# Two routed-expert stages rank their experts and use 96 and 32 slot columns for three pairs; a third stage gathers in halves

## The chip, the cores and the metric

The program runs on one core of a Trainium2 chip. The metric is the time of one execution in microseconds (us) on that core; three runs of the kernel before give a median of 3031.14 us (3026.56 to 3033.29). The engines work in parallel and meet at semaphores: PE is TensorE (matmuls; PEld is its weight load), DVE is VectorE, ACT is ScalarE, POOL is GpSimd, SP is SyncE, which here issues most of the DMAs.

## The reference

Two transformer blocks over 512 tokens of width 1024, in float32. The first block is a mixer followed by an expert-choice feed-forward layer: 16 experts of hidden width 1024, each taking its 64 best tokens. The second block has two layers (a retention and attention mixer, then a latent-attention and gated-linear mixer), each followed by a routed feed-forward layer:

```
g_idx = argmax(x @ w_grp + b_grp)                 # one of 4 groups
top_l, top_e = top_k(logits of that group's 8 experts, 2)
eid = g_idx * 8 + top_e                           # 2 of 32 experts for each token
hdn = silu(xb @ w_gate[e]) * (xb @ w_up[e])       # 1024 -> 512
y   = (hdn @ w_down[e]) * gate                    # 512 -> 1024, added into the token's row
```

512 tokens make 1024 choices over 32 experts, 32 for each on average, but nothing evens them out. An expert must serve every token that chose it. Evaluated on its inputs, the reference's router gives these counts. First routed layer: experts 27, 17 and 23 have 80, 78 and 77 tokens, the next 60, and the three emptiest (7, 10 and 9) have 5, 9 and 10. Second routed layer: the fullest have 60, 52 and 44 tokens, the emptiest 11, 14 and 17, and none is above 64.

## The kernel before

The work is a chain of stages with a barrier between them. Weights stream through a ring of six 2 MB buffers. SP issues each load when the buffer that it goes into has been freed: PE counts `weights_used` up after its last matmul on an expert's load.

`expert_stage` (the first block's experts) takes the 16 experts in 8 pairs. The 128 columns of the array hold two strips of 64 slots, one for each expert of the pair. PE does for each pair: the gate matmuls (L1691), then the scatter of the pair before (L1718, one-hot times results; DVE adds each of its 8 blocks into the token rows at L1539), then a wait until all 8 are added, the up matmuls, the gather of the next pair's rows by one-hot matmuls into banks 0 and 1 (L1669, 96 matmuls), the transposes of the hidden rows (L1735), the transposes of the next pair's gated one-hot into bank 0 (L1677) once ACT has read the gathered rows out of banks 0 and 1 (L1593, 8 instructions), and the down matmuls (L1706).

`token_stage` (the second block's experts, run twice, for layers 0 and 1) takes 32 experts in 16 pairs, experts 2x and 2x+1 as pair x, each with 64 slots in its own strip of 64 columns. It has two buffers more than the ring (eight in all), so loads run ahead. For each pair PE does gate and up matmuls (L1962, 2 x 8 steps of two matmuls, one for each strip), the gather of the next pair (L1951), four transposes (L1990), and the down matmuls (L1973, 8 steps of two). Each float32 matmul shows as two records. DVE makes the one-hots for the next pair (L1885, L1888); at the start of the stage it also works out where each token's result row lies (`rows_of_choices`, L2863 to L2880). ACT evacuates, and SP stores 128 rows for each pair. The last store is issued by ACT (L1931).

`extra_slots` follows. Each expert with more than 64 tokens takes another turn with another 64 slots, called a lap: its three loads come again, and gather, gate and up (L2453), transposes and down (L2464) run alone. The number of laps is read from the counts on the chip; with none the stage is skipped by a branch. `combine_and_norm` then fetches two result rows for each token by indirect DMA (L2505, on POOL).

Of the kernel before, what the change touches and what calls it, by code (L numbers as in the profile page):

```python
# [10 lines left out]

# [5 lines left out]
P = 128  # L17
# [30 lines left out]
MORE = 2  # L48
WIDE = RING + MORE


# [1376 lines left out]
def expert_stage(m, w, E, first_load, src, posg, X, iota, affine, ends, values, cols, xT):  # L1428
# [24 lines left out]
    with stage(m) as (sem, sb):  # L1453
# [36 lines left out]
        with nc.Block() as block:  # L1490
# [23 lines left out]
            def _(dve):  # L1514
                def onehots(x):


                    wait(dve, onehot_turned, x)
                    wait(dve, onehot_ready, x)
# [67 lines left out]
            def _(act):  # L1587
# [45 lines left out]
                def keep(t):  # L1633
                    act.wait_ge(m.weights_used, last + t + 1)
                    act.activation(dv[:, t, :], B[6 + t % 2][:, :], ACT.Copy).then_inc(kept, 1)

                inputs(0)
                turned(0, 0)
                run(act, pair)
# [14 lines left out]
            def _(pe):  # L1654
# [6 lines left out]

                def gather(x):
                    pe.wait_ge(onehot_ready, x + 1)
                    wait(pe, onehot_T_ready, x)
                    for c in range(NC):
# [6 lines left out]
                    mm.then_inc(gathered, 1)  # L1672

                def turn_onehot(x):
                    pe.wait_ge(input_ready, x + 1)
                    for t in range(NT):
# [3 lines left out]
                def into_hidden(x, part):  # L1680
# [3 lines left out]
                    for l in range(per):  # L1684
                        ws = [slot(x, part * third + 2 * l + e) for e in range(2)]
                        for c in range(chunks):
                            dc = l * chunks + c
                            for b in range(NB):
                                for e in range(2):
                                    rows = slice(e * SLOTS, (e + 1) * SLOTS)  # L1690
                                    mm = pe.matmul(B[2 + 2 * part + b][rows, :], xe[:, dc, rows], ws[e][:, c, b * COLS:(b + 1) * COLS],  # L1691
                                                   start=(dc == 0), stop=(dc == NC - 1))
                                    if c == chunks - 1 and b == NB - 1:
                                        mm.then_inc(m.weights_used, 1)

# [25 lines left out]
                def pair(x, parity):  # L1721
# [40 lines left out]

                gather(0)
                turn_onehot(0)
                run(pe, pair)
                scatter(pairs - 1, 1)
# [11 lines left out]
def token_stage(m, w, E, first_load, R, out_rows, first_lap, more, i):  # L1778
# [24 lines left out]
    with stage(m) as (sem, sb):  # L1803
# [6 lines left out]
        hT = sb("hidden_T", [P, NF, P])  # L1810
        ye = sb("expert_out", [P, D])
        Q = [sb("choice_slot", [P, NT, 2]), sb("choice_far", [P, NT, 2]), sb("choice_prod", [P, NT, 2, E]), sb("lap_step", [P, laps]),
             sb("laps_of", [P, E, laps]), sb("laps_before", [P, E + 1]), sb("own_laps", [P, E]),
             sb("laps_ended", [1, MOST_LAPS, E]), sb("lap_owner", [1, MOST_LAPS])]
        choice_order, laps_known = sem("choice_order", "laps_known")
        (slots_copied, onehot_ready, gathered, input_ready) = sem(
# [21 lines left out]
        with nc.Block() as block:  # L1838
            @block.sync
            def _(sp):  # L1840
                m.load_until(sp, first_load + RING)

                def issue(g, r, q):

                    k, x = loads * r + q, r if isinstance(g, int) else 4 * g + r
                    sp.wait_ge(m.weights_used, (k if isinstance(g, int) else 4 * loads * g + k) + (base - WIDE + 1))
                    src_w, chunks, cols = pair_loads(wg, wu, wd, x)[q][1]
                    dst, arrived, _ = home(k, chunks, cols)
                    sp.dma_start(dst, src_w).then_inc(arrived, 16)

# [5 lines left out]

                for q in range(MORE, loads):
                    issue(0, 1, q)
                store(0)
                with sp.Fori(0, (pairs - 4) // 4) as g:  # L1860
                    for r in range(2, 6):
                        for q in range(loads):
                            issue(g, r, q)
                        store(4 * g + (r - 1))
                for r in range(pairs - 2, pairs):
                    for q in range(loads):
                        issue(0, r, q)
                    store(r - 1)
# [10 lines left out]
            def _(dve):  # L1879
                def onehots(x):  # L1880

                    wait(dve, gathered, x)
                    at = slice(2 * x, 2 * x + 2) if isinstance(x, int) else bass.ds(2 * x, 2)
                    wait(dve, onehot_ready, x)
                    dve.tensor_copy(at_pair[:, :, :], pos[:, at, :]).then_inc(slots_copied, 1)  # L1885
                    dve.wait_ge(slots_copied, x + 1)
                    for t in range(NT):
                        ins = dve.tensor_tensor(oh[:, t, :, :], lane, at_pair[:, :, t:t + 1].to_broadcast([P, 2, SLOTS]), ALU.is_equal)  # L1888
                    ins.then_inc(onehot_ready, 1)
# [10 lines left out]
                onehots(0)  # L1900
                rows_of_choices(dve, Order(dve, choice_order), laps_known, E, R, Q)
                run(dve, pair)

# [30 lines left out]
            def _(pe):  # L1934
# [9 lines left out]
                def gather(x):  # L1944
# [9 lines left out]
                    mm.then_inc(gathered, 1)  # L1954

                def into_hidden(g, r, part):

                    ws = [slot(g, r, part * third + e) for e in range(2)]
                    for c in range(NC):
                        for e in range(2):  # L1960
                            rows = slice(e * SLOTS, (e + 1) * SLOTS)
                            mm = pe.matmul(B[2 + 2 * part][rows, :], xe[:, c, rows], ws[e][:, c, :],  # L1962
                                           start=(c == 0), stop=(c == NC - 1))
                            if c == NC - 1:
                                mm.then_inc(m.weights_used, 1)

                def down(g, r):
                    ws = [slot(g, r, 2 * third + e) for e in range(2)]
                    for c in range(NF):
                        for b in range(2):  # L1970
                            for e in range(2):
                                rows = slice(e * SLOTS, (e + 1) * SLOTS)
                                mm = pe.matmul(B[6 + b][rows, :], hT[:, c, rows], ws[e][:, c, b * COLS:(b + 1) * COLS],  # L1973
                                               start=(c == 0), stop=(c == NF - 1))
                                if c == NF - 1 and b == 1:
                                    mm.then_inc(m.weights_used, 1)
# [879 lines left out]

def rows_of_choices(dve, order, laps_known, E, R, Q):

# [11 lines left out]
    dve.tensor_tensor(ended[:, :, :], over(before[0:1, 1:E + 1], MOST_LAPS), R.lane[0:1, 0:MOST_LAPS].unsqueeze(2).to_broadcast([1, MOST_LAPS, E]), ALU.is_lt)  # L2870
    order.then(dve.scalar_tensor_tensor(own[:, :], R.lane[:, 0:E], -1.0, before[:, 0:E], ALU.mult, ALU.add))
    order.then(dve.tensor_scalar(own[:, :], own[:, :], float(SLOTS), float(E * SLOTS), ALU.mult, ALU.add))
# [3 lines left out]
    order.then(dve.scalar_tensor_tensor(slot[:, :, :], R.best[:, :, :], float(SLOTS), slot[:, :, :], ALU.mult, ALU.add))  # L2876
    dve.tensor_copy(count[:, 0:1], before[0:1, E:E + 1]).then_inc(laps_known, 1)
# [1227 lines left out]
```

## Time and profile before

| what | value |
|---|---|
| median of 3 runs | 3031.14 us (3026.56 to 3033.29) |
| profiled execution | 3035.76 us, its span 3034.0 us |
| busy share of the span | PE 86%, DVE 29%, ACT 21%, POOL 8% |
| HBM read | 727.07 MB, 248 GB/s over the span |
| first block's experts | about 631 to 1130 us |
| token stage, layer 0 and layer 1 | 1534 to 2016 us, 2506 to 2989 us |

The profile comes from one execution. Its page cuts the span into 40 slices of 75.85 us; a digit is a busy share in tenths. In the groups, "128*64" is the part of the array that a matmul uses (rows*columns), and the busy time of a group is the union of its records, so two matmuls that run side by side count once. Matmul ends are modelled: the starts are the firmer numbers.

### The profile page before, as it was taken

The numbers are of one execution on the slowest core, as the hardware profiler recorded it, in microseconds if no ns is written. First come the engines' busy times: TensorE is split into PE (matmuls) and PEld (weight loads), VectorE is DVE, ScalarE is ACT, GpSimd is POOL, SyncE is SP. The second block draws the span as 40 slices with busy tenths as digits, with TensorE's granted clock in tenths as the row PEclk, the third lists the DMA queues.
The fourth block names the chain that finished last, engine by engine and source line by source line (L and its number), as shares of the span: only waits on it lengthen the run. The fifth ranks groups of instructions, "written<-read, shape, count | busy, mean of one in ns | idle before, by whom it ended". The sixth has DMA issues, their size and how long they took to land. (4 is left out here: it accounts for less than half of the span.)

```text
span 3034.0 us, 42491 instructions
## 1 busy us (share of the span) xinstructions
PE 2606.5 (86%) x17577; PEld 1352.2 (45%) x17577; DVE 879.1 (29%) x1831; ACT 623.0 (21%) x1213; POOL 238.5 (8%) x213
## 2 busy tenths in 40 slices
PE   6997787869999999998889989974998889988983
PEld 3544686433334334445454444432346644434441
DVE  2664573331121121456430000003333651000002
ACT  4412442310001011333111101102223321110112
POOL 0100443100000000001100000001001320000001
PEclk8998898879999999999989999997999889999997
DMA  8231202549999983001569999994303227999996
GB/s 316 84 136 59 72 4 82 192 186 418 417 415 413 399 340 122 22 1 56 188 265 424 429 428 429 428 382 168 105 1 132 76 96 296 429 427 427 427 428 242
DMA packets 109843, 755.43 MB, mean 249 GB/s; under 512 B 20980, under 2 KB 24416, under 8 KB 70768
## 3 DMA queue, kind: packets, MB, share of 16 engines
q1 hardware_dynamic: 106224, 738.38, 59.6%
q0 software_dynamic: 2592, 12.58, 1.1%
q8 instruction: 125, 2.05, 0.3%
q10 hardware_dynamic: 864, 2.10, 0.2%
q14 instruction: 38, 0.31, 0.0%
HBM read 727.07 MB, written 25.97 MB: 248 GB/s over the span
## 5 line engine op out<-in xcount | busy, mean ns | idle before, releaser
L1962 PE MATMUL bank<-ring,expert_in 128*64 128x512 f32 x1536 | 343.5, 602 | 21.8 <-DMA ring<-in_moe_w_up_dram 18.7
L1897 DVE TENSOR_TENSOR hidden<-silu_gate,bank 128x512 f32<-128x512 f32 x32 | 33.7, 1054 | 736.9 <-PE bank L1962 736.9
L1691 PE MATMUL bank<-ring,expert_in 128*64 128x512 f32 x1024 | 224.8, 597 | 8.2 <-DVE home L1539 5.5
L1962 PEld LDWEIGHTS bank<-ring,expert_in 128*64 128x64 f32 x1536 | 121.2, 139 | 238.0 <-issue 235.3
L1973 PE MATMUL bank<-ring,hidden_T 128*64 128x512 f32 x768 | 170.1, 595 | 31.8 <-ACT hidden_T L1921 31.8
L1951 PEld LDWEIGHTS bank<-onehot,x_part 128*128 128x128 bf16 x3072 | 175.3, 99 | 31.4 <-issue 24.3
L1951 PE MATMUL bank<-onehot,x_part 128*128 128x128 bf16 x3072 | 180.8, 221 | 6.8 <-DVE onehot L1888 6.8
L1691 PEld LDWEIGHTS bank<-ring,expert_in 128*64 128x64 f32 x1024 | 73.4, 138 | 157.3 <-issue 141.6
L1706 PE MATMUL bank<-ring,hidden_T 128*64 128x512 f32 x512 | 122.3, 639 | 3.6 <-ACT hidden_T L1614 3.6
L2688 PE MATMUL bank<-ring,home 128*128 128x512 f32 x256 | 118.6, 625 | 6.3 <-PEq L194 6.3
L610 PE MATMUL bank<-home,ring 128*128 128x512 f32 (+1 forms) x320 | 113.9, 515 | 7.6 <-PEq L194 7.6
L2990 PE MATMUL bank<-x_cols,ring 128*128 128x512 f32 x256 | 114.2, 600 | 6.4 <-DMA rotary<-in_rot_diff_dram 6.4
L1911 ACT ACTIVATE expert_in<-bank 128x512 f32<-128x512 f32 x64 | 34.7, 595 | 410.2 <-PE bank L1951 410.2
L1962 PE MATMUL bank<-home,expert_in 128*64 128x512 f32 x256 | 116.8, 611 | 0.0
L1973 PEld LDWEIGHTS bank<-ring,hidden_T 128*64 128x64 f32 x768 | 54.5, 137 | 131.9 <-issue 104.4
L3795 PE MATMUL bank<-x_cols,ring 128*128 128x512 f32 (+2 forms) x224 | 100.8, 616 | 2.1 <-PEq L194 2.1
L2505 POOL DMA_INDIRECT chosen_rows<-expert_rows,row_of_choice x16 | 17.2, 1076 | 1070.6 <-POOLq L194 560.2
L610 PEld LDWEIGHTS bank<-home,ring 128*128 128x128 f32 x320 | 61.3, 193 | 57.2 <-issue 53.4
L655 PE MATMUL bank<-ring,home 128*128 128x512 f32 x192 | 84.4, 596 | 0.0
L1925 ACT ACTIVATE expert_out<-bank 128x512 f32<-128x512 f32 x64 | 34.7, 594 | 235.1 <-PE bank L1973 235.1
L2688 PEld LDWEIGHTS bank<-ring,home 128*128 128x128 f32 x256 | 50.8, 201 | 71.3 <-issue 71.3
L2990 PEld LDWEIGHTS bank<-x_cols,ring 128*128 128x128 f32 x256 | 48.6, 193 | 65.9 <-issue 58.7
(653 smaller groups left out, 3711.8 us busy)
## 6 DMA issues: line engine op xcount, KB each, us to landing
ring<-in_moe_w_gate_dram SPq DMA_DIRECT2D x52, 2048.0 KB, 20.1
ring<-in_moe_w_up_dram SPq DMA_DIRECT2D x50, 2048.0 KB, 24.7
ring<-in_moe_w_down_dram SPq DMA_DIRECT2D x50, 2048.0 KB, 26.6
ring<-in_w_gate_dram SPq DMA_DIRECT2D x32, 2048.0 KB, 13.1
ring<-in_w_up_dram SPq DMA_DIRECT2D x32, 2048.0 KB, 14.5
ring<-in_w_down_dram SPq DMA_DIRECT2D x32, 2048.0 KB, 16.0
ring<-in_w_mod_dram SPq DMA_DIRECT2D x12, 2048.0 KB, 10.3
home<-in_moe_w_down_dram SPq DMA_DIRECT2D x9, 2048.0 KB, 27.7
```

The source lines that it names most:

```text
L610: mm = pe.matmul(B[g % 4][:, 0:SEGS[r][1]], m.slot(n)[:, k, f % 4 * P:f % 4 * P + P], aT[:, k, where[r]], start=(k == 0), stop=(k == NC - 1))
L655: mm = pe.matmul(B[g % 4][:, :], aT[:, k, t * P:(t + 1) * P], m.slot(m.in1[4 + s])[:, k, :], start=(k == 0), stop=(k == NC - 1))
L1691: mm = pe.matmul(B[2 + 2 * part + b][rows, :], xe[:, dc, rows], ws[e][:, c, b * COLS:(b + 1) * COLS], start=(dc == 0), stop=(dc == NC - 1))
L1706: mm = pe.matmul(B[6 + b][rows, :], hT[:, fc, rows], ws[e][:, c, b * COLS:(b + 1) * COLS], start=(fc == 0), stop=(fc == NF - 1))
L1911: ins = act.activation(xe[:, 4 * c:4 * c + 4, :], B[c][:, :].rearrange("p (c s) -> p c s", c=4), ACT.Copy)
L1925: ins = act.activation(ye[:, b * COLS:(b + 1) * COLS], B[6 + b][:, :], ACT.Copy)
L1951: mm = pe.matmul(B[c // 4][:, c % 4 * P:(c % 4 + 1) * P], src[part][:, t, c * P:(c + 1) * P], oh[:, t, :, :], start=(k == 0), stop=(k == 3 ...
L1962: mm = pe.matmul(B[2 + 2 * part][rows, :], xe[:, c, rows], ws[e][:, c, :], start=(c == 0), stop=(c == NC - 1))
L1973: mm = pe.matmul(B[6 + b][rows, :], hT[:, c, rows], ws[e][:, c, b * COLS:(b + 1) * COLS], start=(c == 0), stop=(c == NF - 1))
L2688: mm = pe.matmul(B[2 * (t % 2) + a][:, :], lhs(k)[:, t * P:(t + 1) * P], m.slot(n)[:, k, :], start=(k == 0), stop=(k == NC - 1))
L2990: mm = pe.matmul(B[g % 2][:, :], m.slot(n)[:, k, h * P:(h + 1) * P], xT[:, k, :], start=(k == 0), stop=(k == NC - 1))
L3795: mm = pe.matmul(B[job % 2][rows[0]:rows[1], :], m.slot(n)[:, k, at:at + size], xT[:, k, :], start=(k == 0), stop=(k == NC - 1))
```

## The change

There are two parts that don't depend on each other.

In `expert_stage` PE's order becomes: gate, scatter of the pair before, up (the wait on the last additions moves into it, one bank at a time, with the steps regrouped so that bank 4 gets two steps before bank 5's first), the one-hot transposes of the next pair, the second half of the gather (bank 1), the transposes of the hidden rows, the first half of the gather (bank 0), down. ACT's order follows.

In both token stages a new function, `places_of_experts`, ranks experts 4 to 31 by their counts at the start of the stage. Experts 0 to 3 stay the first two pairs. The middle pairs are by rank. The last three pairs hold the three fullest with the three emptiest of the ranked ones. In those pairs the full expert has 96 slots and the empty one 32. The full one's matmul becomes two, of 64 and of 32 columns, so each step has three matmuls instead of two. SP and DVE read the expert's number for each place from SBUF (`value_load`), since weight addresses and slot columns now depend on it. DVE's loop runs over fewer pairs and the last four stand written out.

```diff
+FIXED = 4
+UNEVEN = 3
+MANY, FEW = 3 * SLOTS // 2, SLOTS // 2
...
@@ expert_stage, ScalarE @@
                     if more:
-                        inputs(x + 1)
+                        turned(x + 1, 1 - parity)
                     act.wait_ge(hidden_turned, x + 1)
...
                     if more:
-                        turned(x + 1, 1 - parity)
+                        inputs(x + 1)
@@ expert_stage, TensorE @@
+                        for at, b, more in itertools.product(range(0, chunks, 2), range(NB), range(2)):
+                            c = at + more
                             dc = l * chunks + c
+                            if part and dc == 0:
+                                wait(pe, added, 8 * x - 1 + b)
...
                         scatter(x - 1, 1 - parity)
-                        pe.wait_ge(added, 8 * x)
                     into_hidden(x, 1)
                     if more:
-                        gather(x + 1)
+                        turn_onehot(x + 1)
+                        gather(x + 1, 1)
                     pe.wait_ge(hidden_ready, x + 1)
...
                     mm.then_inc(hidden_turned, 1)
                     if more:
-                        turn_onehot(x + 1)
+                        gather(x + 1, 0)
                     pe.wait_ge(hidden_T_ready, x + 1)
@@ token_stage, SyncE @@
+                def experts_at(x):
+                    at = [slice(2 * x + e, 2 * x + e + 1) if isinstance(x, int) else bass.ds(2 * x + e, 1) for e in range(2)]
+                    return [sp.value_load(who[0:1, a], min_val=0, max_val=E - 1) for a in at]
...
+                sp.wait_ge(places_known, 1)
                 with sp.Fori(0, (pairs - 4) // 4) as g:
@@ token_stage, VectorE @@
+                        for e in range(2):
+                            at = slice(2 * x + e, 2 * x + e + 1) if isinstance(x, int) else bass.ds(2 * x + e, 1)
+                            one = dve.value_load(who[0:1, at], min_val=0, max_val=E - 1)
+                            ins = dve.tensor_copy(at_pair[:, e:e + 1, :], pos[:, bass.ds(one, 1), :])
...
+                places_of_experts(dve, order, places_known, E, R, K, who)
...
+                rows_of_choices(dve, order, laps_known, E, R, Q, K[-1])
@@ token_stage, TensorE @@
+                even = [(0, slice(0, SLOTS), True), (1, slice(SLOTS, P), True)]
+                uneven = [(0, slice(0, SLOTS), False), (0, slice(SLOTS, MANY), True), (1, slice(MANY, P), True)]
+                strips_of = lambda g, r: uneven if isinstance(g, int) and r >= pairs - UNEVEN else even
...
-                        for e in range(2):
-                            rows = slice(e * SLOTS, (e + 1) * SLOTS)
+                        for e, rows, ends in strips_of(g, r):
                             mm = pe.matmul(B[2 + 2 * part][rows, :], xe[:, c, rows], ws[e][:, c, :],
                                            start=(c == 0), stop=(c == NC - 1))
@@ new function (24 instructions; the five on 28 x 28 elements and the last are shown) @@
+def places_of_experts(dve, order, places_known, E, R, K, who):
+    order.then(dve.scalar_tensor_tensor(key[:, :], total, float(E), R.lane[:, 0:E], ALU.mult, ALU.subtract))
+    order.then(dve.tensor_tensor(pairs[:, :, :], over(key[:, late], ranked), by_other(key[:, late]), ALU.is_gt))
+    order.then(dve.tensor_reduce(rank[:, :], pairs[:, :, :], AX_X, ALU.add))
...
+    order.then(dve.tensor_tensor(pairs[0:1, :, :], over(key[0:1, late], ranked), by_other(R.lane[0:1, late]), ALU.is_equal))
+    order.then(dve.tensor_tensor(pairs[0:1, :, :], pairs[0:1, :, :], over(R.lane[0:1, late], ranked), ALU.mult))
+    order.then(dve.tensor_reduce(step[0:1, :], pairs[0:1, :, :], AX_X, ALU.add))
...
+    order.then(dve.tensor_tensor(R.ahead[:, :, :], R.ahead[:, :, :], over(shift[:, :], NT + 1), ALU.add))
```

The added shift takes 32 slots from a full expert's count and adds 32 to an empty one's, so a full expert needs a lap only above 96 tokens and an empty one only above 32.

## Rows read from the trace of the kernel before

**Rows 1.** Page, part 2: the span in 40 slices of 75.85 us.
```profile
DMA  8231202549999983001569999994303227999996
```
**Rows 2.** Line L1962 of the token stages: what ended its idle time (us, times).
```profile
  DMA ring<-in_moe_w_up_dram: 18.7, 9
  DMA home<-in_moe_w_up_dram: 5.6, 4
```
**Rows 3.** Stretches of the token stages: us, busy by engine (x instructions), clock, DMA share, GB/s.
```profile
1917.10:2006.30 89.20, 77.51 (x497) 34.21 (x494) 5.26 (x13) 9.77 (x18) 0.00 (x0) 0.98 1.00 426
...
2561.50:2589.50 28.00, 26.70 (x199) 12.52 (x197) 2.13 (x6) 3.26 (x6) 0.00 (x0) 1.00 1.01 418
2890.50:2979.60 89.10, 77.17 (x496) 33.66 (x493) 5.29 (x13) 9.77 (x18) 0.00 (x0) 0.98 1.01 427
```
**Rows 4.** Timeline after layer 0's token stage: start us, us, engine, line.
```profile
2016.02 0.39 ACTq L1931 DMA_DIRECT2D expert_rows<-expert_out  x1
...
2048.15 1.19 SPq L2376 DMA_DIRECT2D expert_rows<-x_out  x2
2050.67 0.34 SPq L2367 DMA_DIRECT2D ring<-in_moe_w_gate_dram  x1
...
2090.49 1.04 POOL L2505 DMA_INDIRECT chosen_rows<-expert_rows,row_of_choice  x1 [560.18 <-POOLq L194]
```
**Rows 5.** Timeline after layer 1's token stage.
```profile
2989.37 0.34 ACTq L1931 DMA_DIRECT2D expert_rows<-expert_out  x1
...
3000.00 0.98 POOL L2505 DMA_INDIRECT chosen_rows<-expert_rows,row_of_choice  x1 [498.36 <-PEq L2488]
```
**Rows 6.** Waits of the whole span, those of the laps: us in total, times, longest.
```profile
DVE x_hidden L2402 <- ACT x_silu L2417: 43.4, 3, 16.3
```
**Rows 7.** Timeline of TensorE: four strips of 32 columns, then 128 columns.
```profile
24.46 3.64 PE L229 MATMUL bank<-ring,c_strips 128*32 128x512 f32 x32
28.04 1.05 PE L309 MATMUL bank<-pick_strips,mod_parts 128*128 128x2 f32 x8
```
**Rows 8.** Timeline of TensorE, first block's experts: 64 columns, 128, and 64 again.
```profile
976.09 1.03 PE L1691 MATMUL bank<-ring,expert_in 128*64 128x512 f32 x4
977.05 5.53 PE L1669 MATMUL bank<-onehot,normed_part 128*128 128x128 bf16 x96
...
985.66 0.66 PE L1677 MATMUL bank<-const,onehot_gate 128*128 128x128 f32 x4 [2.19 <-ACT expert_in L1593]
986.71 1.05 PE L1706 MATMUL bank<-ring,hidden_T 128*64 128x512 f32 x2 [0.39 <-ACT hidden_T L1614]
```
**Rows 9.** Stretches of one pair of the first block's experts (columns as in Rows 3).
```profile
925.00:928.80 3.80, 3.41 (x8) 1.03 (x10) 0.00 (x0) 0.75 (x2) 0.00 (x0) 0.55 0.98 418
...
915.70:977.10 61.40, 58.04 (x319) 23.13 (x318) 11.99 (x29) 5.44 (x13) 0.00 (x0) 0.97 0.97 410
...
925.40:940.40 15.00, 15.00 (x62) 4.89 (x64) 0.00 (x0) 0.35 (x1) 0.00 (x0) 0.89 0.86 348
940.40:954.70 14.30, 14.30 (x69) 4.62 (x65) 1.29 (x2) 0.00 (x0) 0.00 (x0) 1.00 1.00 427
```
**Rows 10.** TensorE's waits, 690 to 1100 us: us in total, times, longest.
```profile
PE bank L1677 <- ACT expert_in L1593: 13.1, 6, 2.2
PE bank L1691 <- DVE home L1539: 5.5, 7, 0.8
```
**Rows 11.** Timeline at the start of layer 0's token stage, VectorE and TensorE.
```profile
1536.68 0.68 DVE L2870 TENSOR_TENSOR laps_ended<-laps_before,slot_lane 1x512 f32<-1x512 f32 x1
1537.29 0.17 DVE L2871 SCALAR_TENSOR_TENSOR own_laps<-slot_lane,laps_before 128x32 f32<-128x32 f32 x1
...
1543.02 0.69 DVE L1888 TENSOR_TENSOR onehot<-slot_lane,pair_slots 128x128 bf16<-128x128 f32 x3
...
1557.78 5.53 PE L1951 MATMUL bank<-onehot,x_part 128*128 128x128 bf16 x96
```
**Rows 12.** DMA issues: KB each, median us from issue to landing.
```profile
ring<-in_moe_w_gate_dram SPq DMA_DIRECT2D x52, 2048.0 KB, 20.1
```

More of the change, by code:

```diff
@@ L1515, in onehots @@
                 def onehots(x):
-                    wait(dve, onehot_turned, x)
+                    wait(dve, gathered, x)
                     wait(dve, onehot_ready, x)
@@ L1660, in slot, with gather @@
                     return m.ring[:, n % RING, 0:chunks * cols].rearrange("p (c f) -> p c f", c=chunks)
[L1662 to L1665, printed above, removed]
+                def gather(x, half):
+                    if half:
+                        pe.wait_ge(onehot_ready, x + 1)
+                    else:
+                        pe.wait_ge(onehot_T_ready, x + 1)
+                    for c in range(4 * half, 4 * half + 4):
                         k = 0
@@ L1671, in gather @@
                                 k += 1
-                    mm.then_inc(gathered, 1)
+                    if half == 0:
+                        mm.then_inc(gathered, 1)
                 def turn_onehot(x):
-                    pe.wait_ge(input_ready, x + 1)
+                    pe.wait_ge(onehot_ready, x + 1)
+                    wait(pe, input_ready, x)
                     for t in range(NT):
@@ L1685, in into_hidden @@
                         ws = [slot(x, part * third + 2 * l + e) for e in range(2)]
-                        for c in range(chunks):
+                        for at, b, more in itertools.product(range(0, chunks, 2), range(NB), range(2)):
+                            c = at + more
                             dc = l * chunks + c
-                            for b in range(NB):
-                                for e in range(2):
-                                    rows = slice(e * SLOTS, (e + 1) * SLOTS)
[L1691 to L1694, printed above, removed]
+                            if part and dc == 0:
+                                wait(pe, added, 8 * x - 1 + b)
+                            for e in range(2):
+                                rows = slice(e * SLOTS, (e + 1) * SLOTS)
+                                mm = pe.matmul(B[2 + 2 * part + b][rows, :], xe[:, dc, rows], ws[e][:, c, b * COLS:(b + 1) * COLS],
+                                               start=(dc == 0), stop=(dc == NC - 1))
+                                if c == chunks - 1 and b == NB - 1:
+                                    mm.then_inc(m.weights_used, 1)
                 def down(x):
@@ L1841, in _, with issue @@
                 m.load_until(sp, first_load + RING)
[L1843 to L1849, printed above, removed]
+                def experts_at(x):
+                    at = [slice(2 * x + e, 2 * x + e + 1) if isinstance(x, int) else bass.ds(2 * x + e, 1) for e in range(2)]
+                    return [sp.value_load(who[0:1, a], min_val=0, max_val=E - 1) for a in at]
+                def issue(g, r, qs):
+                    if r < 2:
+                        parts = [l for _, l in pair_loads(wg, wu, wd, r)]
+                    else:
+                        two = [expert_loads(wg, wu, wd, e) for e in experts_at(r if isinstance(g, int) else 4 * g + r)]
+                        parts = [l for both in zip(*two) for l in both]
+                    for q in qs:
+                        k = loads * r + q
+                        sp.wait_ge(m.weights_used, (k if isinstance(g, int) else 4 * loads * g + k) + (base - WIDE + 1))
+                        src_w, chunks, cols = parts[q]
+                        dst, arrived, _ = home(k, chunks, cols)
+                        sp.dma_start(dst, src_w).then_inc(arrived, 16)
                 def store(x):
@@ L1900, in _ @@
                 onehots(0)
-                rows_of_choices(dve, Order(dve, choice_order), laps_known, E, R, Q)
-                run(dve, pair)
+                order = Order(dve, choice_order)
+                places_of_experts(dve, order, places_known, E, R, K, who)
+                dve.tensor_scalar(lane_uneven[:, SLOTS:MANY], R.lane[:, 0:FEW], float(SLOTS), None, ALU.add)
+                dve.tensor_copy(lane_uneven[:, 0:SLOTS], R.lane[:, 0:SLOTS])
+                order.then(dve.tensor_copy(lane_uneven[:, MANY:], R.lane[:, 0:FEW]))
+                rows_of_choices(dve, order, laps_known, E, R, Q, K[-1])
+                dve.wait_ge(places_known, 1)
+                pair(0)
+                with dve.Fori(1, pairs - UNEVEN - 1) as x:
+                    pair(x)
+                for x in range(pairs - UNEVEN - 1, pairs):
+                    pair(x)
             @block.scalar
@@ L1959, in into_hidden @@
                     for c in range(NC):
-                        for e in range(2):
-                            rows = slice(e * SLOTS, (e + 1) * SLOTS)
+                        for e, rows, ends in strips_of(g, r):
                             mm = pe.matmul(B[2 + 2 * part][rows, :], xe[:, c, rows], ws[e][:, c, :],
                                            start=(c == 0), stop=(c == NC - 1))
-                            if c == NC - 1:
+                            if c == NC - 1 and ends:
                                 mm.then_inc(m.weights_used, 1)
@@ L1970, in down @@
                         for b in range(2):
-                            for e in range(2):
-                                rows = slice(e * SLOTS, (e + 1) * SLOTS)
+                            for e, rows, ends in strips_of(g, r):
                                 mm = pe.matmul(B[6 + b][rows, :], hT[:, c, rows], ws[e][:, c, b * COLS:(b + 1) * COLS],
                                                start=(c == 0), stop=(c == NF - 1))
-                                if c == NF - 1 and b == 1:
+                                if c == NF - 1 and b == 1 and ends:
                                     mm.then_inc(m.weights_used, 1)
@@ L2859, in rows_of_choices @@
+def rows_of_choices(dve, order, laps_known, E, R, Q, base):
     laps = T // SLOTS - 1
@@ L2870, in rows_of_choices @@
     dve.tensor_tensor(ended[:, :, :], over(before[0:1, 1:E + 1], MOST_LAPS), R.lane[0:1, 0:MOST_LAPS].unsqueeze(2).to_broadcast([1, MOST_LAPS, E]), ALU.is_lt)
-    order.then(dve.scalar_tensor_tensor(own[:, :], R.lane[:, 0:E], -1.0, before[:, 0:E], ALU.mult, ALU.add))
-    order.then(dve.tensor_scalar(own[:, :], own[:, :], float(SLOTS), float(E * SLOTS), ALU.mult, ALU.add))
+    order.then(dve.tensor_scalar(own[:, :], before[:, 0:E], float(SLOTS), float((E - 1) * SLOTS), ALU.mult, ALU.add))
+    order.then(dve.tensor_tensor(own[:, :], own[:, :], base[:, :], ALU.subtract))
     order.then(dve.tensor_tensor(prod[:, :, :, :], R.one[:, :, :, :], wide(own[:, :]), ALU.mult))
```

63 lines of the change are left out of this document (49 added, 14 removed).

## The prediction

> **What bounds the kernel now.** I read the page's slices first, then the stretches and waits of the stages that the diff touches. In the slices [rows 1] DMA stands at 9 in the first block's experts (slices 9 to 13, counted from 0) and in both token stages (21 to 26, 34 to 38), and is at 4 in slice 27, 2048 to 2124 us: there the laps run.
>
> Token stages: DMA and TensorE are close. A pair moves 6 loads of 2.1 MB and stores 0.5 MB, 13.1 MB, which at 427 GB/s is 30.7 us. TensorE alone needs 28.0 us, seen in the stretch of 28.0 us, early in layer 1, where loads are ahead [rows 3]. The stretch from the transposes of the last pair but three to those of the last (three intervals) takes 89.2 and 89.1 us at 426 and 427 GB/s. TensorE's own floor for it is 28.0 + 28.0 + 22.7 (the last pair has no next gather, which is 5.3 us of starts) = 78.7, so it waits there for some 10.5 us. Over both stages the waits on up weights alone come to 24 us [rows 2].
>
> Laps: three, since the laps' silu is waited for 3 times [rows 6], and all after layer 0. They match the three experts above 64 tokens.
>
> First block's experts: a pair takes 61.4 us at a mean of 410 GB/s, though DMA does 427 where TensorE frees buffers in time and 348 where it doesn't [rows 9]. So TensorE sets the pace and DMA is just behind: 25.2 MB for a pair at 428 is 58.8 us.
>
> **The laps go.** The counts 80, 78 and 77 fit 96 slots and 5, 9 and 10 fit 32, so layer 0 has no lap. Cost now: from ACT's last store at 2016.02 to POOL's first fetch at 2090.49, 74.5 us [rows 4]. Layer 1 has no laps and takes the same road in 3000.00 - 2989.37 = 10.6 us [rows 5]. Nothing was loaded ahead for the next stage behind the laps that would now be late. Gain 63.8 us. Bounds: 61 to 66, as the branch and barrier vary.
>
> **First block's order.** In each pair after the first, four things: (1) up now waits for bank 4's additions only: the 0.8 us waits [rows 10] go. (2) The one-hot transposes needed ACT to have read all gathered rows, 2.2 us idle each [rows 8, 10]; now bank 0 is free when they run, and ACT's 8 reads come in the 13 us of down. (3) The 0.39 us in front of down goes, as ACT copies the hidden rows during half a gather (2.7 us). (4) After the idle time the granted clock is 0.55 (near the lower level, 1.2 GHz), which makes down's first steps 0.83 instead of 0.43 us [rows 9]: four of them, 1.7 us. In sum 0.8 + 2.2 + 0.4 + 1.7 = 5.1 us; TensorE's pair would be 56.3, and DMA's 58.8 is late next. So 2.5 us for each of six intervals, 15 in all. Bounds: 3 (if waits for DMA bring the low clock back each pair and half of the rest is lost) and 18 (7 pairs). I take 15. The one-hots are ready 10 us before their new use, so their earlier need costs nothing.
>
> **Ranking.** The new function has 24 VectorE instructions; three more fill the lane table and rows_of_choices has three more. Five work on 784 elements; 512 took 0.68 us, and from 32 elements (0.17) to 512 that makes 0.001 us an element, so about 1.0 each. The other 25: 0.2 each, as the starts of small ones lie 0.2 apart [rows 11], two of 256 elements at 0.4. Sum 10.5 us. They stand in front of the one-hots for pair 1, which are ready at 1543.9 and wanted at 1557.8 [rows 11]: 13.9 us of cover, 3.4 left. Queued behind them: those one-hots only, and SP's wait for the ranks, which comes after pair 0's store, later than 10 us. I take 1 us a stage for a late fetch of code or the like; bounds 0 and 10 (no cover, the chain at double price).
>
> **Reading the expert numbers.** SP reads two numbers a pair. Between the issue of a lap's store (2048.15 + 1.19) and its next load (2050.67) lie 1.3 us with one such read and a branch [rows 4], so at most 2.7 a pair. Loads are issued a median of 20.1 us before they land and need 4.9 each [rows 12], so some 15 us are queued: hidden. If the queue ran dry it would be 2.7 x 14 pairs = 38 us a stage, the upper bound. VectorE reads two as well, with 20 us of cover. Nothing.
>
> **The uneven pairs.** This decides. Each of 24 steps of such a pair (16 gate and up, 8 down) has a matmul of 64 columns and two of 32. Now two of 64 run side by side: the weight loads come in pairs 0.43 us apart, two passes a step, 0.86 us. Four strips of 32 run side by side too: 32 records in 3.64 us [rows 7], eight groups at 0.43 and a tail. Mixed widths the trace doesn't show. It does show what a change of width costs. Of the four records at 976.09 the last two start 0.43 later, at 976.52, and would be through at 976.95; the 128-column gather starts at 977.05 [rows 8]. After the strips of 32 the last group starts at 24.46 + 7 x 0.43 = 27.5, is through at 27.9, and 128 columns start at 28.04 [rows 7]. So each change leaves 0.10 us, and nothing of the new width starts before the old is through; but there the columns overlap, so it isn't shown for separate columns. Low bound: widths mix freely, 0. Then 0.2 a step (two gaps, work still side by side), 4.8 a pair. High bound: the two passes of each strip alternate, four changes, 4 x 0.43 + 4 x 0.10 - 0.86 = 1.26 a step. I take the case of two changes with nothing side by side across them: 0.86 + 0.10 + 0.86 + 0.10 - 0.86 = 1.06 a step, 25.4 a pair, 76 for the three. The gap is the same after 32 and after 64 columns, which looks like an array that must be empty before its division changes. DMA's slack takes 10.5 of it: 65.8 a stage, 131.6 in all. Both stages pay, layer 1 for nothing.
>
> The Trainium skill says this outright in "TensorEngine Tiling (Array Packing)", Key Properties: changing the tiling mode, as against the tile, drains TensorE. By that rule the sum is the one just taken; without it, the price of the uneven pairs is near 0. The gap of 0.10 us agrees with it, though no row has 32 beside 64 columns.
>
> **The sum** against the profiled execution, 3035.8 (0.15% above the median): - 63.8 - 15 + 2 + 131.6 = 3090.6. Against the median of 3031.1: + 54.8, so 3086 us.
>
> **Rivals.**
> (A) Widths mix side by side. For it: strips of equal width do, each with its own stream. Against: the gap at each change. Then - 63.8 - 15 + 2 = - 76.8: 2954 us; with 0.2 us a step, 4.8 a pair, which DMA's slack takes, the same. This is the other side. It decides where the added price of a step is below 0.68 us: the gain of 76.8 is used up when each stage loses 38.4, with the slack 48.9 in its 72 steps.
> (B) As forecast, with the passes alternating: 1.26 a step, 91 a stage less 10.5, 160 in all: 3115.
> (C) The ranking or the reads surface: 10 us a stage in either case: 3106 or 2974. Against: the covers above.
> (D) A lap stays, if counts on the chip differ from the reference's. One lap costs about 20 us. 80 is 16 below 96, so near-ties can't do it.
>
> **Chances.** Forecast 0.57, B 0.05, C on the slow side 0.04: slower 0.66. A 0.28, C on the fast side and D 0.04: faster 0.32. Between, 0.02; a measurement of this kernel can't tell less than 0.2%, 6 us, from no change. The forecast's own range is 3060 to 3112. Both sides have weight, so the range goes from 2947 to 3112.
>
> **What would show it.** Right: in the last three pairs the interval between transposes is near 53 us (44 for the first of them, which has only gate and up), DMA falls below 5 tenths there, and the starts of 32-column records never lie within 0.43 us of a 64-column one; L2453 is gone; the first block's pairs are 58.8 to 59.5 us apart, and L1677 waits for nobody. Wrong: starts of 64 and 32 columns within 0.05 us of each other and intervals near 30 us. Then A holds.

## The result and the profile after

| kernel | median, us | spread, us | against before |
|---|---|---|---|
| before | 3031.58 (4 runs) | 3026.56 to 3033.29 | |
| after | 3101.64 (4 runs) | 3093.77 to 3103.67 | 1.0221 (95%: 1.0206 to 1.0236) |

The change costs 70 us. The forecast was 3086, 15.6 us too low; its direction and its main term held. The profiled execution of after took 3103.67 us with a span of 3101.9 (before: 3035.76 and 3034.0).

First the slices of after's page (77.5 us each), which answer to [rows 1].

```profile
DMA  8231203369999932004399999724003169999943
GB/s 309 82 135 56 71 3 123 146 277 428 428 428 428 428 137 104 14 20 187 154 402 428 429 428 428 290 89 146 0 13 159 66 253 424 429 428 430 406 184 121
...
HBM read 710.29 MB, written 25.18 MB: 237 GB/s over the span
```

The laps' loads are gone, 17 MB of reads (727.07 MB before). Each token stage now ends at 7 and 2 tenths (slices 25 and 26, 1939 to 2094 us) or at 4 and 3 (38 and 39), where before it ran at 9 to its end: the loads are no longer late there, because TensorE is slower than they are.

The stretches of the last three pairs answer to [rows 3]: us, then busy time by engine, clock, DMA share, GB/s.

```profile
1904.10:2055.70 151.60, 146.50 (x623) 35.54 (x620) 6.15 (x23) 9.78 (x18) 0.00 (x0) 1.00 0.68 275
1950.00:2004.90 54.90, 53.60 (x248) 13.76 (x246) 2.56 (x11) 3.26 (x6) 0.00 (x0) 1.00 0.68 271
2578.00:2606.00 28.00, 26.70 (x198) 12.55 (x196) 2.29 (x7) 3.26 (x6) 0.00 (x0) 1.00 1.00 428
```

The first row is 151.6 us where 89.2 stood, at 275 GB/s where 426 stood. The second is one interval between transposes, 54.9 us, with TensorE busy for 53.6 of it. The third is an even pair, still 28.0 us. The granted clock is 1.00 of 2.4 GHz in all three, so it has no part in these stretches.

Inside one uneven pair, TensorE's timeline (start, duration, line, part of the array, records):

```profile
1912.88 1.57 PE L2011 MATMUL bank<-x_cols,expert_in 128*64 128x512 f32 x3
1913.84 0.62 PE L2011 MATMUL bank<-home,expert_in 128*32 128x512 f32 x1
1914.29 0.59 PE L2011 MATMUL bank<-x_cols,expert_in 128*32 128x512 f32 x1
1914.29 0.59 PE L2011 MATMUL bank<-home,expert_in 128*32 128x512 f32 x1
1914.82 1.62 PE L2011 MATMUL bank<-x_cols,expert_in 128*64 128x512 f32 x3
1915.83 0.62 PE L2011 MATMUL bank<-home,expert_in 128*32 128x512 f32 x1
1916.27 0.59 PE L2011 MATMUL bank<-x_cols,expert_in 128*32 128x512 f32 x1
1916.28 0.59 PE L2011 MATMUL bank<-home,expert_in 128*32 128x512 f32 x1
1916.80 1.62 PE L2011 MATMUL bank<-x_cols,expert_in 128*64 128x512 f32 x3
```

A group of three is two passes of the 64-column strip and the first pass of one 32-column strip; the other strip's first pass and both second passes are the rows of one. The steps begin at 1912.88, 1914.82 and 1916.80. The first follows 64-column work and takes 1.94 us; from then on a step takes 1.98 us (1.985 unrounded), where an even step takes 0.86. The second passes of the two 32-column strips start together (1916.27 and 1916.28), so strips of one width do run side by side. Over the last three pairs of both layers no 32-column start lies within 0.52 us of a 64-column one; 0.52 us is the distance from the second pass of the 64 columns to the first of the 32.

After layer 0's stage, in answer to [rows 4]:

```profile
2075.79 0.39 ACTq L1977 DMA_DIRECT2D expert_rows<-expert_out  x1
...
2087.32 1.04 POOL L2553 DMA_INDIRECT chosen_rows<-expert_rows,row_of_choice  x1 [571.89 <-POOLq L199]
```

11.5 us instead of 74.5: no lap is left.

TensorE's waits in the first block's experts, 690 to 1090 us, in answer to [rows 10]:

```profile
PE bank L1702 <- DMA ring<-in_w_gate_dram: 16.5, 8, 2.7
PE bank L1746 <- DVE hidden L1576: 2.0, 1, 2.0
PE bank L1717 <- ACT hidden_T L1619: 1.2, 1, 1.2
```

The waits for ACT before the one-hot transposes (now L1686) and for the additions (DVE, before up) are gone. Weights are waited for instead, 16.5 us.

Where the 67.9 us between the two spans lie, marked by the same instructions in both traces:

| stretch | before | after | difference |
|---|---|---|---|
| start to pair 0's transposes, first block | 676.7 | 672.7 | -4.0 |
| to pair 7's transposes | 425.2 | 413.9 | -11.3 |
| to the 13th pair's transposes, layer 0 | 815.3 | 817.5 | +2.2 |
| last three pairs and last store, layer 0 | 98.9 | 171.7 | +72.8 |
| to POOL's first fetch (the laps) | 74.5 | 11.5 | -62.9 |
| to the 13th pair's transposes, layer 1 | 800.0 | 799.0 | -1.0 |
| last three pairs and last store, layer 1 | 98.9 | 170.2 | +71.3 |
| to the end | 44.6 | 45.3 | +0.7 |

The differences are taken before rounding, and sum to 67.9. The first row holds the opening of the block, whose work is the same up to pair 0's gather. Over the kernels below that have after's first block it lies anywhere between 669.8 and 676.4 us, so its 4 us are scatter between executions.

Layer 0's last three pairs cost 1.5 us more than layer 1's for a reason beside the steps. The first two down steps of the very last pair ran at a lower granted clock, near the 1.2 GHz level:

```profile
2057.00:2060.40 3.40, 3.35 (x6) 0.38 (x6) 0.00 (x0) 0.00 (x1) 0.00 (x0) 0.56 0.00 0
```

Before it TensorE had waited 1.21 us, run four transposes, and waited 0.69 us. In layer 1 the same waits precede the same steps, and the clock stays at 1.00, so this is scatter of one execution and no part of the change.

### The profile page after: what moved, and what is told of

Its sections match the earlier page's. It is cut to its first block and busy times, and to the rows that moved or that the text cites. A ratio compares the mean times of both kernels' runs of the same rounds, so it can differ in the third digit from the quotient of the medians.

```text
span 3101.9 us, 42254 instructions
## 1 busy us (share of the span) xinstructions
PE 2707.5 (87%) x17325; PEld 1332.6 (43%) x17325; DVE 893.3 (29%) x1922; ACT 618.0 (20%) x1200; POOL 238.5 (8%) x213
## 5 line engine op out<-in xcount | busy, mean ns | idle before, releaser
L2011 PE MATMUL bank<-ring,expert_in 128*64 128x512 f32 (+1 forms) x1664 | 410.6, 599 | 22.9 <-DMA ring<-in_moe_w_up_dram 20.5
L2011 PEld LDWEIGHTS bank<-ring,expert_in 128*64 128x64 f32 (+1 forms) x1664 | 122.5, 133 | 305.4 <-issue 295.9
L1702 PE MATMUL bank<-ring,expert_in 128*64 128x512 f32 x1024 | 230.8, 608 | 19.6 <-DMA ring<-in_w_gate_dram 16.5
L2021 PE MATMUL bank<-ring,hidden_T 128*64 128x512 f32 (+1 forms) x832 | 205.5, 598 | 31.8 <-ACT hidden_T L1967 31.8
L1702 PEld LDWEIGHTS bank<-ring,expert_in 128*64 128x64 f32 x1024 | 75.2, 140 | 172.6 <-issue 147.5
L2021 PEld LDWEIGHTS bank<-ring,hidden_T 128*64 128x64 f32 (+1 forms) x832 | 56.4, 132 | 165.4 <-issue 137.9
L2011 PE MATMUL bank<-home,expert_in 128*64 128x512 f32 (+1 forms) x256 | 119.7, 603 | 0.0
L1717 PE MATMUL bank<-ring,hidden_T 128*64 128x512 f32 x512 | 114.6, 606 | 1.2 <-ACT hidden_T L1619 1.2
L1544 DVE TENSOR_TENSOR home<-home,bank 128x512 f32<-128x512 f32 x64 | 43.8, 686 | 131.9 <-PE bank L1729 131.9
## 6 DMA issues: line engine op xcount, KB each, us to landing
ring<-in_w_down_dram SPq DMA_DIRECT2D x32, 2048.0 KB, 16.9
```

Source lines behind the costliest of these rows:

```text
L1544: dve.tensor_tensor(X[:, t, cut], X[:, t, cut], B[4 + dh][:, :], ALU.add).then_inc(added, 1)
L1717: mm = pe.matmul(B[6 + b][rows, :], hT[:, fc, rows], ws[e][:, c, b * COLS:(b + 1) * COLS], start=(fc == 0), stop=(fc == NF - 1))
```

## The experiments

The theory under test: a step that changes from 64 to 32 columns and back keeps nothing side by side across the change, and that alone turns the change into a loss. Rivals: it is the number of matmuls (three for two); it is only the gaps at the changes; or it is the ranking and the scattered order of the experts. The other half, the first block, had its own question: which of its edits brings the gain.

**Four strips of one width.** The full expert's 64-column matmul is cut in two of 32. The work, the slots and the ranking stay; there are more matmuls, but every strip of the step has one width.

```diff
-uneven = [(0, slice(0, SLOTS), False), (0, slice(SLOTS, MANY), True), (1, slice(MANY, P), True)]
+uneven = [(0, slice(0, FEW), False), (0, slice(FEW, SLOTS), False), (0, slice(SLOTS, MANY), True), (1, slice(MANY, P), True)]
```

> The uneven pairs' steps as four matmuls of 32 columns (three strips for the full expert, one for the empty one) instead of 64, 32 and 32. Theory (a change of strip width lets nothing run across it; strips of one width run side by side): a step falls from 1.98 us to 0.86, both token stages lose their 72.8 and 71.3 us against before, intervals between transposes in the last three pairs near 29 to 31 us: 3101.6 - 144 = 2958 us, 2.4% faster than before. Rival (each further matmul in a step costs TensorE time, whatever its width): four instead of three make it slower than after, about 3101.6 + 72 = 3174 us.

Measured: 2952.23 us (2948.70 to 2960.46), against the kernel before on the same chip 0.9756 (0.9738 to 0.9774). The whole loss turns into a gain. TensorE's timeline (first fence) and the stretch of the last three intervals of layer 0, between this run's own transposes (second; columns as above):

```profile
1915.16 7.07 PE L2011 MATMUL bank<-ring,expert_in 128*32 128x512 f32 x64 [2.29 <-DMA ring<-in_moe_w_up_dram]
1922.17 5.53 PE L1997 MATMUL bank<-onehot,x_part 128*128 128x128 bf16 x96
...
1929.45 1.07 PE L2021 MATMUL bank<-ring,hidden_T 128*32 128x512 f32 x8 [1.30 <-ACT hidden_T L1967]
```

```profile
1896.90:1985.80 88.90, 77.29 (x751) 31.78 (x748) 6.15 (x23) 9.77 (x18) 0.00 (x0) 0.98 1.01 426
```

Eight steps, 64 records, take 7.07 us with the tail of the last group, 0.88 each: the price of two strips of 64. The three intervals are back at 88.9 us, at 426 GB/s, and TensorE waits 2.29 us for an up load. So more matmuls cost nothing here, and the count is refuted as the cause. It isn't the shared data either: three of these four strips read one expert's weights and run side by side. This version beats both kernels.

**One 96-column matmul.** The full expert's two matmuls become one; each step has two matmuls again.

```diff
-uneven = [(0, slice(0, SLOTS), False), (0, slice(SLOTS, MANY), True), (1, slice(MANY, P), True)]
+uneven = [(0, slice(0, MANY), True), (1, slice(MANY, P), True)]
```

> The full expert's 96 columns as one matmul (which takes the 128-column form) beside one of 32 columns: two matmuls a step, as in an even pair, but of two widths. Theory: two changes a step and nothing side by side, 0.86 + 0.10 + 0.86 + 0.10 = 1.92 to 1.99 us a step: 3090 to 3102 us, as after. Rival (the number of matmuls sets the price): back to two a step, about 2958 us.

Measured: 3100.83 us (3096.83 to 3104.36), 1.0237 (1.0220 to 1.0254) against the kernel before. The same as after, with one matmul less in each step.

```profile
1909.90 1.10 PE L2011 MATMUL bank<-x_cols,expert_in 128*96 128x512 f32 x2
1910.93 1.04 PE L2011 MATMUL bank<-home,expert_in 128*32 128x512 f32 x2
1911.91 1.10 PE L2011 MATMUL bank<-x_cols,expert_in 128*96 128x512 f32 x2
1912.94 1.04 PE L2011 MATMUL bank<-home,expert_in 128*32 128x512 f32 x2
```

The 96-column and the 32-column matmul use different columns, and still take turns: 2.01 us a step. (A row of two is the two passes of one strip.) Three matmuls or two, it is the change of width that counts.

**The widths one after the other.** All steps of the 64-column strip run first, then all steps of the two 32-column strips. The matmuls are the same as in after, but an up or gate part has one change of width inside it where it had 15. Counted in the trace, a stage has 17 changes instead of 143.

```diff
-strips_of = lambda g, r: uneven if isinstance(g, int) and r >= pairs - UNEVEN else even
+strips_of = lambda g, r: [uneven[:1], uneven[1:]] if isinstance(g, int) and r >= pairs - UNEVEN else [even]
...
-for c in range(NC):
-    for e, rows, ends in strips_of(g, r):
+for strips, c in itertools.product(strips_of(g, r), range(NC)):
+    for e, rows, ends in strips:
...
```

> The same three matmuls in each step of an uneven pair, but each phase first runs all its steps of 64 columns and then all of 32, so the changes of width fall from two a step to two a phase. Theory: the gaps of 0.10 us and the slower second pass go, but 64 and 32 columns still don't overlap: a step costs 0.86 + 0.86 = 1.72, 20.6 us a pair more than an even one, 62 a stage less 10.5 of DMA slack: 2958 + 103 = 3061 us. Rival 1 (only the changes themselves cost): near 2960 us. Rival 2 (the third matmul costs by itself): same as after, 3102 us.

Measured: 3056.78 us (3053.86 to 3071.26), 1.0104 (1.0074 to 1.0134).

```profile
1909.47 5.43 PE L2011 MATMUL bank<-x_cols,expert_in 128*64 128x512 f32 x12
1914.29 0.62 PE L2011 MATMUL bank<-home,expert_in 128*32 128x512 f32 x1
1914.73 0.59 PE L2011 MATMUL bank<-x_cols,expert_in 128*32 128x512 f32 x1
1914.74 0.59 PE L2011 MATMUL bank<-home,expert_in 128*32 128x512 f32 x1
1915.16 0.59 PE L2011 MATMUL bank<-x_cols,expert_in 128*32 128x512 f32 x1
```

A 64-column strip by itself has its passes 0.43 us apart, and so have the two 32-column strips together. This version splits the price in two. The last three pairs and the store take 153.2 and 153.3 us (98.7 and 98.9 with four strips, 171.7 and 170.2 in after). So some 54.4 us of a stage are the lost side-by-side work (less the loads' slack, and with the 17 changes left), and 16.9 us, from layer 1, are the 126 changes that went: 0.13 us for each. (Layer 0 gives 18.5, with 1.6 of it the low clock shown above.) A step says the same: 1.985 us less four intervals of 0.43 leaves 0.27 for two changes. The rival of the gaps alone falls: they are a quarter of the loss. By the medians this version is 44.9 us faster than after, of which the two stages hold 35.4; the rest lies in stretches that the edit doesn't touch.

**The first block's change alone.** The kernel before with only after's `expert_stage`; the diff is that part of the diff shown above.

> The kernel before with the changed order of the first block's experts alone. Theory: the spans in the trace after show this stage 15 us shorter, with nothing given back later: 3031.6 - 15 = 3016.6 us, pairs 57 to 60 us apart. Rival (part of the 15 us came from elsewhere, such as the clock of that run): under 8 us of gain, above 3024 us.

Measured: 3014.84 us (3013.44 to 3016.00), 0.9952 (0.9936 to 0.9969).

**Uneven pairs in layer 0 only.** In layer 1 the experts are ranked and taken in ranked order, but each pair has two even strips.

```diff
+uneven_pairs = UNEVEN if i == 0 else 0
...
-strips_of = lambda g, r: uneven if isinstance(g, int) and r >= pairs - UNEVEN else even
+strips_of = lambda g, r: uneven if isinstance(g, int) and r >= pairs - uneven_pairs else even
```

> Layer 0's token stage runs the uneven pairs (96 and 32 columns); layer 1's has its experts ranked and taken in the ranked order but holds two even 64-column strips a pair. My theory (a step that changes strip width lays its four starts one behind the other) gives one stage back: 3101.6 less about 72 = 3030, between 3025 and 3036, and its layer 1 intervals of about 89 us against 152 in layer 0. The rival, that the ranking or the irregular order of the experts costs by itself, would leave layer 1's last three pairs over 100 us and the time over 3045.

Measured: 3028.92 us (3018.73 to 3031.88, 10 runs), 0.9991 (0.9978 to 1.0004). Its last three intervals in layer 0 and in layer 1:

```profile
1897.60:2049.20 151.60, 146.50 (x623) 35.54 (x620) 6.17 (x23) 9.77 (x18) 0.00 (x0) 1.00 0.68 275
...
2880.00:2970.90 90.90, 77.50 (x494) 34.34 (x493) 5.60 (x15) 9.77 (x18) 0.00 (x0) 0.98 1.01 427
```

One stage's price comes back: 72.7 us by the medians, and in the traces 68.0 of layer 1's 71.3 (the last three pairs and the store go from 170.2 to 102.2; 98.9 before). The 3.3 us that are left aren't the ranked order, since the next run has it in the same stage and takes 98.7. So the ranked order costs nothing that can be seen. In layer 0 the uneven pairs buy off the laps (62.9) for 72.8, and the first block pays the difference. Even where laps existed, the uneven pairs lose about 10 us.

**Ranking, and no uneven pair at all.** As above with `uneven_pairs = 0` in both layers; the laps stay.

> The first block's change and the ranking with its value reads in both token stages, all pairs even (64 and 64 columns, so laps may stay). My theory: the ranking chain lies beside the gathers of layer and block before it and costs 0 to 1 us a stage: the time of the first-block change alone, 3015, between 3012 and 3020. The rival, that the ranking surfaces at 10 us a stage: 3035.

Measured: 3018.98 us (3013.62 to 3024.09, 6 runs), 0.9959 (0.9943 to 0.9975). Its interval overlaps that of the first block's change alone, so the ranking with its reads costs nothing that these runs resolve; 10 us in each of the two stages is excluded. VectorE in after shows the chain's size:

```profile
1519.82 0.18 DVE L2911 SCALAR_TENSOR_TENSOR count_key<-tokens_ahead,slot_lane 128x32 f32<-128x32 f32 x1
1520.04 0.97 DVE L2912 TENSOR_TENSOR rank_pairs<-count_key 128x784 f32<-128x784 f32 x1
1521.05 0.97 DVE L2913 TENSOR_REDUCE rank<-rank_pairs 128x28 f32<-128x784 f32 x1
...
1527.82 0.32 DVE L2936 TENSOR_TENSOR tokens_ahead<-tokens_ahead,slot_shift 128x160 f32<-128x160 f32 x1
```

8.3 us from the first to the last instruction, with the five on 784 elements at 0.97. TensorE meanwhile runs the first gather, and then the gate and up steps:

```profile
1529.03 13.95 PE L2011 MATMUL bank<-ring,expert_in 128*64 128x512 f32 x64 [1.18 <-ACT expert_in L1957]
1542.91 5.53 PE L1997 MATMUL bank<-onehot,x_part 128*128 128x128 bf16 x96
```

The second gather, which needs the one-hots behind the chain, starts without waiting. TensorE's waits around the opening of the stage are the same five as in the kernel before, each equal to 0.1 us.

**The first block's order without its finer wait,** and **the finer wait without the order.** Both start from the kernel before. The first takes the new order of gather, transposes and ScalarE's copies, and keeps the one wait on all additions:

```diff
                         scatter(x - 1, 1 - parity)
                         pe.wait_ge(added, 8 * x)
                     into_hidden(x, 1)
...
                     if more:
-                        gather(x + 1)
+                        turn_onehot(x + 1)
+                        gather(x + 1, 1)
...
```

The second takes only the wait in up, bank by bank, with its steps regrouped:

```diff
+                        for at, b, more in itertools.product(range(0, chunks, 2), range(NB), range(2)):
...
+                            if part and dc == 0:
+                                wait(pe, added, 8 * x - 1 + b)
...
-                        pe.wait_ge(added, 8 * x)
```

> The kernel before with only the order of the first block's gather and transposes changed (half the gather, the transposes, the other half); the wait of the up step on all additions stays as it was. My theory: TensorE's pair falls from 61.4 to about 57 us, below the 58.8 us in which the weights come, so the whole gain of the first block, about 15 us, is there: 3016, between 3012 and 3020. The rival, that the gain is the wait taken bank by bank: 3025 or more.

> The kernel before with only the wait of the first block's up step taken bank by bank, the gather and the transposes in their old order. My theory: a pair goes from 61.4 to about 60.6 us, 0.8 us over 7 intervals is 5 to 6 us: 3024 to 3027. The rival, that this wait is the whole of the gain: 3016.

Measured: the order alone 3015.70 us (3013.54 to 3023.11, 6 runs), 0.9956 (0.9940 to 0.9973); the wait alone 3022.60 us (3015.74 to 3027.76, 12 runs), 0.9976 (0.9965 to 0.9987), 1.4 us below the range expected for it; the kernel before beside them 3029.34 (25 runs). TensorE's waits, 690 to 1090 us, with the order alone and then with the wait alone:

```profile
PE bank L1697 <- DMA ring<-in_w_gate_dram: 13.5, 8, 2.6
PE bank L1697 <- DVE home L1541: 5.5, 7, 0.8
```

```profile
PE bank L1679 <- ACT expert_in L1595: 13.1, 6, 2.2
PE bank L1710 <- ACT hidden_T L1616: 2.3, 6, 0.4
PE bank L1695 <- DMA ring<-in_w_gate_dram: 1.5, 2, 1.1
```

With the order alone the 5.5 us for the additions are still waited for, and the time is that of the full first-block change: DMA has become the pace, and what TensorE saves beyond it only lengthens its wait for weights (13.5 us here, 16.5 in after). With the wait alone the 5.5 us go and the pair falls to a median of 60.4 us, TensorE's pace still. So the two gains, 13.6 and 6.7 us, don't add up: together they give 14.4. The medians alone don't prove that, as the interval of the 14.4 goes from 9 to 19; the traces support it. From pair 0's transposes to pair 7's it is 425.2 us before, 413.6 with the order alone, 418.1 with the wait alone and 412.2 with both: 11.6 and 7.0 alone, 13.0 together. The finer wait in after is worth 1 us or nothing, since the order has already brought TensorE below the loads.

## Why the prediction was right, and where it was off

**The uneven pairs** (predicted: 1.06 us a step, 25.4 a pair, 65.8 a stage). The mechanism was the one named: two changes of width a step, nothing side by side across them. Most of the signs it gave came true: intervals of 45.9, 54.9 and 50.8 us (44 and 53 foretold), no mixed starts within 0.43 us, no lap's matmuls. One did not: DMA was to fall below 5 tenths over these intervals, and stood at 1.01, 0.68 and 0.39 of full, 0.68 over the three. The loads of the first uneven pairs still ran at 428 GB/s, and only the last interval was short of them. What the rows of before could not show, that separate columns don't help, the 96-column run shows directly. The size was low. A step takes 1.985 us, 1.13 more than an even one; the first two starts after a change lie 0.48 apart for 64 columns and 0.45 for 32, where 0.43 was assumed from long runs of one width. That is 0.07 in 144 steps, 10 us. The loads' slack gave back 9.8 us a stage and not 10.5 (72 x 1.127 = 81.1, less layer 1's 71.3; in layer 0 the same with the 1.6 us of low clock taken off), 1.3 in both. Together with those 1.6 the term was 144.2 instead of 131.6.

**The laps** (predicted -63.8): -62.9, read from the same two instructions. No lap remained, as the counts said.

**The first block** (predicted -15, six intervals from 61.4 to 58.8). The mechanism held: the three waits went, and DMA's 58.8 us came up behind them. TensorE's own pair was right too: its shortest intervals are 57.1 us with 0.9 of waiting for weights in them, so 56.2 where 56.3 was expected. The granted clock over such an interval is 1.00, and 0.97 stood there before. The risk that the prediction named, that waits for DMA bring the low clock back, came true in three intervals of seven. They have one wait for weights of 2.6 or 2.7 us and a mean clock of 0.97. The 32 records after such a wait take 8.78 us, and 7.09 after a wait of 0.9:

```profile
936.76 8.78 PE L1702 MATMUL bank<-ring,expert_in 128*64 128x512 f32 x32 [2.59 <-DMA ring<-in_w_gate_dram]
```

In the trace the seven intervals are 62.4, 57.1, 58.8, 58.8, 60.5, 57.1 and 59.3, sum 413.9, which is the loads' pace (7 x 58.8 = 412) and little else. Its sign "58.8 to 59.5 us apart" was too narrow. The step that was off is the count of intervals: the seventh was already 58.1 before, as the last pair has no next gather, and had little to give (it lies between 56.4 and 59.3 in the kernels with this edit); the first gained nothing either (62.1 to 62.4, 61.4 before), since it ran at 428 GB/s before as after: its loads were the limit already. That leaves 11.3 us in this trace, and 14.4 by the medians of the run with this edit alone.

**The ranking and the reads** (predicted +1 us a stage): +2.2 in layer 0 and -1.0 in layer 1, up to the 13th pair; in sum 1.2, which is within the scatter. The chain was priced at 10.5 us with 13.9 of cover and its first part took 8.3. TensorE's waits at the opening show no late fetch of code. The reads of expert numbers stayed hidden: with the ranked experts the middle pairs come every 30.6 us at 429 GB/s, the pace of the loads.

**The sum**: against the profiled spans, +12.6 from the uneven pairs, +3.7 from the first block, +0.9 from the laps, -0.7 from the ranking, +0.7 at the end, -4.0 of scatter at the start: 13.1 before rounding, and 54.8 + 13.1 = 67.9. The rest up to the 70.1 between the medians is which execution was profiled.

**The rivals.** That widths mix (2954 us) is refuted for 64 beside 32 columns, and it is, within 2 us, the time of four strips of 32: 2952. The forecast of that case had the right terms and the wrong shape for them. That it meets the time so closely is in part luck: the trace of four strips reaches its 87.0 us below before's span with 61.8 from the laps and 12.7 from the first block, and most of the rest in stretches that the edits don't touch. The alternating passes (1.26 a step) didn't occur: both passes of a strip run before the change. A surfacing ranking and a remaining lap didn't occur.

## What to carry to other kernels

In these runs strips ran side by side in the array only while they had one width. Where slots are needed in the ratio 3 to 1, cut all of them to the smallest width: four matmuls of 32 columns cost as much as two of 64, while 64 and 32, or 96 and 32, cost more than twice as much (1.985 and 2.01 us a step against 0.86). If unlike widths can't be avoided, run all of one width and then all of the other, which took back a quarter of a stage's loss here.

When several waits are removed from an engine that is only a little slower than the loads, the first that brings it under them earns nearly everything and the others little (11.6 us and 1.4 more here, by the traces). Work out the next limit for each interval, the first and last too, before multiplying.

## What the runs showed of the hardware

- The price of a change of width, with float32 matmuls of 512 columns of data: 0.13 us for each change (16.9 us in 126 changes), part as a gap of 0.09 to 0.10 before the new width and part as a longer first interval after it (0.48 us at 64 columns and 0.45 at 32, in place of 0.43). The rows of before had shown only the gap, 0.10.
- A matmul of 96 columns doesn't run beside one of 32 (2.01 us a step). After a change its two passes start 0.51 us apart, against 0.48 for 64 columns.
- Four independent strips of 32 columns keep the full rate over gate, up and down steps, with three strips' data from one expert's weights: 0.88 us a step.
- The granted clock can fall after two short waits and needn't: after waits of 1.21 and 0.69 us around four transposes it was 0.56 for 3.4 us in layer 0 of after, and 1.00 in layer 1.
